# Decoder block: key stage on unnormed rows, one angle table, queries ahead of the conv, shifted copies from two queues

**Trace summary.** The page is one execution under the profiler, slowest core; times in us unless marked ns, Lnnn a source line. Parts: engine busy times, 40 slices in busy tenths (PEclk is TensorE's granted clock), DMA queues, the critical chain, the costliest instruction groups (busy, mean ns, idle before and its releaser), DMA issues.

```text
span 1825.9 us, 37832 instructions; the slowest of 8 cores (1807.2 to 1825.9 us)
## 1 busy us (share of the span) xinstructions
PE 1352.7 (74%) x12025; PEld 811.0 (44%) x12025; DVE 1200.0 (66%) x1894; ACT 982.3 (54%) x1397; POOL 448.6 (25%) x1098
## 2 busy tenths in 40 slices
PE   0577888888328876566777687898885877399988
PEld 0355666666214443122333343455454554154443
DVE  0644445444577776699999999999992565233346
ACT  2343444333226665788888887898774222152123
POOL 2111111100420000443222122222441444330245
PEclk9888999999759999689899998999997998599999
DMA  9722333222453331153323023123333876336643
GB/s 173 137 82 71 93 94 93 65 64 64 96 105 96 95 92 53 25 101 61 59 50 59 13 47 59 16 53 60 63 58 96 289 241 217 102 90 233 236 172 128
DMA packets 94621, 182.59 MB, mean 100 GB/s; under 512 B 22304, under 2 KB 51104, under 8 KB 94432
## 3 DMA queue, kind: packets, MB, share of 16 engines
q1 hardware_dynamic: 70864, 112.36, 19.8%
q0 software_dynamic: 23568, 67.81, 17.6%
HBM read 174.11 MB, written 62.46 MB: 130 GB/s over the span
## 4 chain that ended last, share of the span: by engine, by line
PE 34%; DVE 25%; issue 20%; ACT 7%; DMA 6%; SPq 5%; POOL 2%; DVEq 1%; ACTq 0%; POOLq 0%
DVE s_jnk L1325 9%; PE banks L1897 7%; SPq L694 4%; PE banks L1929 4%; PE banks L1073 4%; PE banks L774 3%; PE banks L786 3%; DVE s_jnk L1316 2%; PE banks L754 2%; DMA s_xtB<-x_own 2%; ACT s_Ab L1275 2%; PE banks L1563 2%; ACT s_Eb L1285 2%; PE banks L737 1%; DMA s_sgab<-sga_d 1%
## 5 line engine op out<-in xcount | busy, mean ns | idle before, releaser
L1325 DVE TENSOR_SCALAR_CACHE_REDUCE s_jnk<-s_sc,s_stt 128x1024 uint8<-128x1024 f32 (+11 forms) x195 | 499.2, 2609 | 33.9 <-POOL s_stt L1413 26.2
L1285 ACT ACTIVATE s_Eb<-banks 128x1024 bf16<-128x1024 f32 x272 | 279.3, 1041 | 108.4 <-PE banks L1231 104.4
L1275 ACT ACTIVATE s_Ab<-banks 128x1024 bf16<-128x1024 f32 (+1 forms) x288 | 280.4, 1012 | 3.4 <-PE banks L1205 3.4
L1228 PE MATMUL banks<-s_ident,s_msk 128*128 128x512 bf16 x544 | 174.5, 404 | 87.7 <-DVE s_msk L1335 80.8
L1231 PE MATMUL banks<-s_qTb,s_KT 128*128 128x256 bf16 x1088 | 174.4, 286 | 0.0
L1073 PE MATMUL banks<-s_wA,s_hTA 128*128 128x512 bf16 (+1 forms) x768 | 125.2, 320 | 34.0 <-DVE s_kir L1143 34.0
L1231 PEld LDWEIGHTS banks<-s_qTb,s_KT 128*128 128x128 bf16 x1088 | 111.4, 102 | 83.1 <-issue 17.0
L1410 POOL TENSOR_SCALAR s_stt<-s_stt,s_Q2tab 128x1 f32<-128x1 f32 x195 | 64.5, 331 | 340.4 <-DVE s_jnk L1325 336.7
L1245 PE MATMUL banks<-s_V,s_Eb 128*128 128x66 bf16 x2176 | 116.2, 196 | 43.1 <-ACT s_Eb L1285 39.8
L1897 PE MATMUL banks<-s_wgu,s_h2T 128*128 x608 | 142.4, 382 | 1.0 <-issue 0.9
L1245 PEld LDWEIGHTS banks<-s_V,s_Eb 128*128 128x128 bf16 x2176 | 94.4, 99 | 102.7 <-issue 94.2
(11 more groups left out here) (290 smaller groups left out, 2539.3 us busy)
## 6 DMA issues: line engine op xcount, KB each, us to landing
s_xtA<-x_full SPq DMA_DIRECT2D x32, 512.0 KB, 3.9
wgub_d<-w_gu POOLq DMA_DIRECT2D x32, 512.0 KB, 10.6
s_wgu<-wgub_d SPq DMA_DIRECT2D x32, 512.0 KB
s_xtB<-x_own SPq DMA_DIRECT2D x16, 512.0 KB, 6.7
wdb_d<-w_down POOLq DMA_DIRECT2D x16, 512.0 KB, 11.7
s_xob<-x_own SPq DMA_DIRECT2D x16, 512.0 KB, 6.3
x_d<-s_x1r SPq DMA_DIRECT2D x16, 512.0 KB
s_wd<-wdb_d SPq DMA_DIRECT2D x16, 512.0 KB
```

The source lines that it names most:

```text
L1228: e.matmul(bk[b + hg][:, 0:512].rearrange("p (a b) -> p a b", a=4), msk[p][:, kb * 128:(kb + 1) * 128], ident[:].unsqueeze(1).to_broadcast ...
L1275: e.activation(Ab[k % 6][:, :, 0:W], two_[:, :, 0:W], AF.Relu).then_inc(a_ring, 1)
L1285: e.activation(Eb[k % 3][:], pair[b // 2][:].rearrange("p (a b) -> p a b", a=8), AF.Exp, scale=ATT_SCALE).then_inc(a_ring, 1)
L1325: e.tensor_scalar(jnk[p][:, 0:L], sc[m % 3][:, 0:L], stt[p][:, 2:3], 0.0, ALU.is_ge, ALU.add, accum_out=stt[p][:, 3:4]).then_inc(v_c[p], 1)
```

**Old kernel.**

| what | value |
|---|---|
| time, median of 3 | 1822.43 us (1821.65 to 1833.94) |
| the profiled execution, its time | 1827.48 us |
| its span on the slowest core | 1825.9 us (cores 1807.2 to 1825.9) |
| PE / DVE / ACT / POOL busy | 74% / 66% / 54% / 25% |
| own stage | 0 to 483 us |
| stage change, up to the first key product | 483 to 537 us |
| key loop | 537 to 720 us |
| attention, tail, experts | 720 us to the end |

**Reference program.**

```python
h = rms_norm(x, g_mix)                       # x * rsqrt(mean(x*x) + EPS) * g
z = h @ w_in
u_conv, q, k, v, qi, ki, wi, gc, ga = split(z)
q, k, qi, ki = rope(q), rope(k), rope(qi), rope(ki)      # 8 heads of 64; ki one head
a, b = split(u_conv)
c = causal_depthwise_conv(a * sigmoid(b), w_dw, taps=31) + b_dw
y_conv = silu(layer_norm(c)) @ w_conv_out
y_attn = attention over the 256 keys that (qi, ki, wi) choose @ w_attn_out
x = x + (sigmoid(gc) * y_conv + sigmoid(ga) * y_attn) @ w_o
x = x + moe(rms_norm(x, g_ffn))              # group top-1, then expert top-2
out = rms_norm(x, g_final)
```

**Change tried.** The key stage turns rows that are only cast to bf16, and multiplies by the row scale when k, ki and v leave PSUM; Pool makes the scale. Blocks of x come in an order in which a core's own block j is at place 2j, so that one angle table, made in the own stage, serves both stages. The key weights are laid out on the host and cast in the own stage. Key buffers lie where the own stage leaves room, so that three key blocks are loaded and cast ahead of the barrier. `own_plan` puts W and Q ahead of conv and ST later. Pool's queue issues two of the four shifts.

```diff
@@ own_plan
-        plan += [("G", r, 0), ("G", r, 1), ("C", r, 0), ("C", r, 1)]
         if r + 1 < NR:
             plan += [("W", r + 1)] + [("Q", r + 1, s, h) for s in range(2) for h in range(2)]
-            plan += [("G", r, 2), ("G", r, 3), ("ST", r)]
-            plan += [("G", r, g) for g in range(4, 8)]
+            plan += [("G", r, 0), ("G", r, 1), ("C", r, 0), ("C", r, 1)]
+            plan += [("G", r, g) for g in range(2, 7)] + [("ST", r), ("G", r, 7)]
             plan += [("QT", r + 1, 0), ("QT", r + 1, 1)]
         else:
-            plan += [("G", r, g) for g in range(2, 6)] + [("ST", r), ("G", r, 6), ("G", r, 7)]
+            plan += [("G", r, g) for g in range(4)] + [("C", r, 0), ("C", r, 1)]
+            plan += [("G", r, g) for g in range(4, 8)] + [("ST", r)] + [("X", qg) for qg in range(4)]
@@ pool_own
+            for k in range(4):
+                e.dma_start(out=wA[:, 2 * k:2 * k + 2, :].rearrange("p a b -> p (a b)"),
+                            in_=wA_d[:, 2176 * k:2176 * k + 2176]).then_inc(d_wA, 16)
             for r in range(NR):
+                e.wait_ge(v_g, 4 * r + 4)
+                if r:
+                    e.wait_ge(o_rf, OAT["C", r - 1, 1] + 1)
+                for cg in range(4):
+                    for t in range(2, 4):
+                        e.dma_start(out=G4[32 * t:32 * t + 32, :, cg, 0:320 - t],
+                                    in_=gT[32 * cg:32 * cg + 32, :, t:320]).then_inc(d_g4p, 16)
@@ sp_own
-                    for t in range(4):
+                    for t in range(2):
                         e.dma_start(out=G4[32 * t:32 * t + 32, :, cg, 0:320 - t],
...
+                if r == NR - 1:
+                    e.wait_ge(o_hb, 3 * NR)
+                    for i in range(3):
+                        keys_load(e, i)
...
-            for s_ in range(2):
-                e.wait_ge(d_qs[s_], 32 * NR)
-            e.wait_ge(d_mcs, 16 * NR)
-            e.wait_ge(d_sgs, 16 * NR)
@@ act_own, after the last gate
+                    if u[0] == "G":
+                        e.wait_ge(o_rf, OAT["T", NR - 1, 2] + 1)
+                        for i_ in range(3):
+                            keys_norm(e, i_)
@@ dve_own
+                if u == ("T", 1, 0):
+                    dve_angles(e, ropeF, NB, d_posF, 0)
                 if u == ("Q", 0, 0, 0):
-                    dve_angles(e, ropeO, NS, d_posO, 0)
                     e.wait_ge(a_sin, 2)
@@ keys
+        def keys_norm(e, i):
+            e.wait_ge(d_xA[i % 3], 16 * (i // 3 + 1))
+            at_least(e, e_tp, i - 3)
+            at_least(e, a_hb, i)
+            e.activation(hb[i % 4][:], xtB[i % 3][:], AF.Square, accum_out=ssK[:, i:i + 1]).then_inc(a_sq, 1)
+            e.wait_ge(a_sq, i + 1)
+            e.activation(hb[i % 4][:], xtB[i % 3][:], AF.Copy).then_inc(a_hb, 1)
@@ pool_keys
-            e.memset(V[:], 1.0).then_inc(p_mem, 1)
+            e.memset(Vh[:, :, :, 64:66], 1.0).then_inc(p_mem, 1)
+            for i in range(NB):
+                e.wait_ge(a_sq, i + 1)
+                e.tensor_scalar(rsK[:, i:i + 1], ssK[:, i:i + 1], 1.0 / D, EPS, ALU.mult, ALU.add).then_inc(g_rm, 1)
+                e.wait_ge(g_rm, i + 1)
+                e.tensor_tensor(rsK[:, i:i + 1], rsK[:, i:i + 1], mhalf[:], ALU.pow).then_inc(v_rs, 1)
@@ pe_keys, after turn(0) and turn(1)
+                kp = pair[1 + i % 2]
+                for c0, n in ((0, 512), (512, 64)):
                     for kc in range(8):
+                        t = e.matmul(kp[:, c0:c0 + n], hTA[i % 3][:, kc, :], wA[:, kc, c0:c0 + n], start=(kc == 0), stop=(kc == 7))
+                t.then_inc(e_k, 1)
+                at_least(e, a_V, i)
+                for kc in range(8):
+                    t = e.matmul(bk[6][:, 0:512], hTA[i % 3][:, kc, :], wA[:, kc, 576:1088], start=(kc == 0), stop=(kc == 7))
+                t.then_inc(e_v, 1)
+                if i + 2 < NB:
+                    turn(i + 2)
+                if i >= 1:
+                    part2(i - 1)
@@ act_keys
             for i in range(NB):
+                if i + 3 < NB:
+                    keys_norm(e, i + 3)
...
+                e.activation(Vv[:, :, 0:64], bk[6][:, 0:512].rearrange("p (h d) -> p h d", h=8), AF.Copy,
+                             scale=rsK[:, i:i + 1]).then_inc(a_V, 1)
@@ dve_keys
+                v.did(e.scalar_tensor_tensor(ta[:].rearrange("p (h d) -> p h d", h=18), kv, rsK[:, i:i + 1],
+                                             ropeF["cos"][:, i, :].unsqueeze(1).to_broadcast([128, 18, 32]), ALU.mult, ALU.mult))
+                e.scalar_tensor_tensor(tb[:].rearrange("p (h d) -> p h d", h=18), kv, rsK[:, i:i + 1],
+                                       ropeF["sin"][:, i, :].unsqueeze(1).to_broadcast([128, 18, 32]), ALU.mult,
+                                       ALU.mult).then_inc(v_kr, 1)
...
+                v.did(e.tensor_tensor(o3[:, :, 0:32], a3[:, :, 0:32], b3[:, :, 32:64], ALU.subtract))
+                v.did(e.tensor_tensor(o3[:, :, 32:64], a3[:, :, 32:64], b3[:, :, 0:32], ALU.add))
+                if i + 2 < NB:
+                    keep(i + 2)
+                v.hold()
+                e.tensor_copy(kr_[:, 576:640], kr_[:, 512:576]).then_inc(v_kir, 1)
```

More of the change, by code:

```diff
@@ L272, in build_nc @@
         A0 = MH.at
[L274 to L282, removed]
+        mU = Mem(TOP - 46144, TOP)
+        wA = sb("wA1", [128, 8, 1088], BF16, mU)
+        cosF = sb("cosF", [128, NB, 32], F32, mU)
+        sinF = sb("sinF", [128, NB, 32], F32, mU)
+        xtB = [sb("xtB%d" % i, [128, D], F32, mU) for i in range(3)]
+        xt_at = mU.at
+        mc_s = sb("mc_s", [128, 2, 8, 128], BF16, mU)
+        sga_s = sb("sga_s", [128, 2, 8, 128], BF16, mU)
+        m2 = Mem(A0, TOP - 46144)
         cs_at = m2.at
@@ L285, in build_nc @@
         csq = sb("csq", [128, 4, 256], F32, m2)
+        G4 = sb("G4", [128, 4, 4, 320], BF16, m2)
         mR = Mem(cs_at, m2.at)
[L287 to L290, removed]
+        tR = {n: sb("own_" + n, [128, NB, 32], t, mR) for n, t in (("ang", F32), ("tmp", F32), ("ki", I32), ("kf", F32))}
+        ropeF = dict(cos=cosF, sin=sinF, pi=sb("posiF", [128, NB], I32, m2), pf=sb("posfF", [128, NB], F32, m2),
+                     iv=sb("ivF", [128, 32], F32, m2), **tR)
         wq = sb("wq", [128, 8, 1032], BF16, m2)
@@ L314, in build_nc @@
         mean = sb("mean", [128, 256], F32, m2)
-        msq = sb("msq", [128, 256], F32, m2)
-        rstd = sb("rstd", [128, 256], F32, m2)
+        msq, rstd = cs1, cs2
         snT = sb("snT", [128, 4, 256], BF16, m2)
         sgc = sb("sgc", [128, 2, 8, 128], F32, m2)
-        mc_s = sb("mc_s", [128, 2, 8, 128], BF16, m2)
-        sga_s = sb("sga_s", [128, 2, 8, 128], BF16, m2)
+        x5 = sgc[:].rearrange("p a b c -> p (a b c)")
+        xtP = [xtB[i][:] for i in range(3)] + [x5[:, 0:1024], x5[:, 1024:2048], nc.alloc_sbuf_tensor_at("s_xt5", [128, D], F32, offset=xt_at)[:]]
         mA = Mem(A0, TOP)
@@ L333, in build_nc @@
         kiT = sb("kiT", [128, S], BF16, mK)
[L334 to L344, removed]
+        m1 = Mem(mK.at, TOP - 46144)
+        hTA = [sb("hTA%d" % i, [128, 8, 128], BF16, m1) for i in range(3)]
+        kr = two("kr", [128, 640], BF16, m1)
+        kA = two("kA", [128, 576], F32, m1)
+        kB = two("kB", [128, 576], F32, m1)
         m3 = Mem(mK.at, TOP)
@@ L420, in build_nc @@
         d_identb = sem("d_identb")
-        d_posO, d_posF = sem("d_pos_own"), sem("d_pos_full")
+        d_posF = sem("d_pos_full")
         d_wq, d_wu_, d_wgate, d_wga, d_wco, d_cv = (sem("d_w_q"), sem("d_w_u"), sem("d_w_conv_gate"), sem("d_w_attn_gate"),
                                                     sem("d_wco"), sem("d_conv"))
-        d_xB = [sem("d_x_own%d" % i) for i in range(3)]
-        d_xA = [sem("d_x_full%d" % i) for i in range(2)]
+        d_xB = [sem("d_x_own%d" % i) for i in range(6)]
+        d_xA = [sem("d_x_full%d" % i) for i in range(3)]
         d_wA = sem("d_w_keys")
@@ L486, in stage_end @@
             eng.wait_ge(s_stage, 5 * k)
[L489 to L514, removed]
         def sp_angles(e, b, pos_d, s):
@@ L660, in load @@
                 r, k = t // 3, t % 3
-                at_least(e, o_hb, t - 2)
+                at_least(e, o_hb, t - 2 if t >= 6 else 0)
                 if k == 2:
-                    e.dma_start(out=xtB[t % 3][0:64, :], in_=x_halo[64 * r:64 * r + 64, :]).then_inc(d_xB[t % 3], 16)
+                    e.dma_start(out=xt(t)[0:64, :], in_=x_halo[64 * r:64 * r + 64, :]).then_inc(d_xB[t % 3 if t >= 6 else t], 16)
                 else:
-                    e.dma_start(out=xtB[t % 3][:], in_=x_own[(2 * r + k) * 128:(2 * r + k + 1) * 128, :]).then_inc(d_xB[t % 3], 16)
-            for t in range(3):
-                load(t)
+                    e.dma_start(out=xt(t)[:], in_=x_own[(2 * r + k) * 128:(2 * r + k + 1) * 128, :]).then_inc(d_xB[t % 3 if t >= 6 else t], 16)
+            load(0)
+            load(1)
+            sp_angles(e, ropeF, pos_full, d_posF)
```

(217 more changed lines are left out.)

91 lines of the change are left out of this document (32 added, 59 removed).

**Effect.** The kernel now needs 8.3% less time.

The changed kernel takes 1673.13 us (median of 4, 1672.68 to 1674.04) against 1822.04 us before: a ratio of 0.917, 95% interval 0.914 to 0.921, or 149 us off. Executions in which the cores of one die show a lower granted clock and the time is some per cent longer are left out of every ratio and reading in this document (one of the run with the queries behind the conv, two of the filled wait, one of the narrow fill, and three of the kernel before beside them).

The account below looks back on a forecast made before the run. The change acts on the first 720 us, with TensorE's own work expected to bound the key loop. Stage change 52, key loop 27 and own rounds 35 sum to 114 us off 1822: 1708 us, range 1685 to 1738.

Parts of the forecast that it names:

- Stage change: Between own-block rounds and key loop, 483 to 537 us: an estimated 4 us is left, about 52 us saved.
- Own rounds: Own-block rounds: nearly all of conv's 50.5 us wait for shifted copies goes, less some losses; 35 us saved.
- The start: Start of the kernel: even, as the angle table is twice as long but starts earlier.
- the later statistics and the last round: Own rounds: loss taken back for statistics meeting the round's end and ACT norming key rows before the last silu; unsized.
- Queries ahead and the split: Own rounds: four query products before conv and copy issue on two queues end nearly all of the 50.5 us wait.
- Key loop: Key loop: a block falls from 5.64 to 4.8 us, bound by TensorE's own work; 27 us saved over 32 blocks.
- The other side: Slower, some 1845 us, if table and copies delay, key loop stays and stage change is partly won; slower had chance 0.02.

Follow-up runs that it names:

- the filled wait: Kernel before with 40 products of 320 columns that nobody reads put on TensorE ahead of each round's conv: ratio 0.992 to the kernel before.
- the narrow fill: Kernel before with Pool's fill of V cut to the two spare columns of each head: 1810.07 us, one run.

**Why the direction was right and the size too small.**

The change took 149 us off, from 1822 to 1673 us; the forecast was 114 off, 1708 us, with 1685 as its lower bound, so the time fell below the range. Main cause: three stretches ahead of the attention lost 51.4, 55.0 and 41.1 us in the traces, 147.5 together (the two traced executions differ by 154). All three were forecast to shrink, by 114 us in all. Of the 33 us more, 14 came in the key loop, 10 in the own rounds and 7 ahead of the first conv, so two terms of the sum failed, own rounds and key loop, and the third was off by 3 us.

- **Stage change: forecast about 52 us off, measured 55.0** (59.0 to 4.0 us between the last product of the own stage and the first key product). Right. With Pool's fill of V alone cut to the columns that are read, 15.7 of them came off. How the other 39 divide over the angle table, the key weights and the norms was not tried; in the trace DVE's two passes of the table follow each other to 527 us, and the norms of the first rows follow them.
- **Own rounds: forecast 35 us off, measured 44.7. This term failed.** It was reckoned as the wait for the shifted copies alone, 50.5 us, less some losses. The wait went by 39.4 us. Left out was what the wait did to the clock: behind some 6 us of idle the granted clock averaged 0.62 through the conv, and its 1024 products took 46.6 us; they now take 32.2. With the idle time of the kernel before filled by products that nobody reads, and the same transfers under way, they took 31.5 us and the kernel 14 us less (10 to 18). So some 14 us of the gain are clock. The loss that the forecast did take back, for the later statistics and the last round, is there: Y waits 24.8 us for ACT in place of 7.5. By the windows the 44.7 us are 30.6 of idle time and 17.5 of busy time in the seven rounds from the first to the last conv, less 3.4 from there to the last product of Y.
- **The start: forecast even, measured 6.7 us off** up to the first conv, which makes the 51.4 us of the first stretch. It could have been more: the gated conv input of round 0 (gT) was ready 14.5 us earlier, but its shifted copies landed 20.5 us behind it in place of 12.8.
- **Queries ahead and the split: forecast to end nearly all of the wait together.** Right for the rounds behind round 0, where 0.9 us of wait are left; round 0 keeps 10.2. The two do not count alike for the wait: with the queries put back behind the conv it is 34.2 us, with all copies on one queue 13.8, with both 60.3. By the ratios to the kernel before, the kernel lost 35, 18 and 65 us by these. With both undone the own stage ended 14 us later than before the change.
- **Key loop: forecast 27 us off, measured 41.1. This term failed too.** The forecast set 4.8 us a block, from 4.6 for TensorE's own work and a margin. The 4.6 was the old period of 5.64 less the idle 1.07: from a batch's first product to the end of the last transpose. Behind an idle stretch that is what the work takes; without one the next batch starts ahead of that end, in the kernel after at 505.37 with the last transpose ending at 505.53, and 4.57 less 0.16 is the 4.41 us at which one block now follows the other. TensorE is busy for 140.19 of 141.20 us. The 0.39 us below 4.8 make 12 of the 14 us over 32 blocks.
- **What closed the key loop.** The forecast named two waits, for the doubled index key and for the next hTA, and more buffers and wider DVE passes as the cure. It was the index key alone, whose product had a single PSUM bank; the changed kernel alternates between two PSUM pairs for k and ki. With that wait moved behind the k and v products in the kernel before, a block fell from 5.64 to 4.54 us, the key loop by 34 us and the kernel by 33 (28 to 39). The timeline had it: the next hTA was written by 601.7 us, during the batch at hand. What the wider passes and the third buffer bring beyond that is at most the remaining 7 us of the stretch.
- **The other side,** a longer table that holds up the first queries and late copies from Pool's queue: the table did not, and Pool's 64 issues took 550 ns at the median, SyncE's 617. Late copies came in round 0 alone, and with all 16 on SyncE's queue they were late there as well, 18.5 us behind the last gT.

**What to carry to other kernels.**

Price a wait of TensorE twice: the idle time, and the products behind it at the lower clock, 14 us beside 39 here. A span that is read behind an idle stretch overstates the period of the loop without it: 4.57 us against 4.41. Before adding buffers or merging passes to a loop, find the one semaphore that closes it and which buffer it guards; here one wait in the wrong place was worth 34 us. Where one consumer waits for many small copies, put independent work in front of it first and then split the issue over two queues: without the work in front 35 us were lost, without the split 18.

**What the runs showed of the hardware.**

- **An idle wait slows what follows it.** Conv products of 256 columns took 417 to 420 ns behind 5.5 us of idle and 272 to 273 ns behind unread products, with the same copies, loads and stores under way (DMA share 0.84 and 0.81 in the 6.5 us from the conv's start). The Trainium skill, in TensorE: Matmul & The Clock Gate, section What's actually happening, says that "the default state is throttled, and activity releases the throttle"; the run with the filled wait agrees.
- **A fill on Pool holds a DVE pass.** A cast of 128x1024 int32 to f32 takes 0.69 us; with Pool's fill of 14.23 us beside it, it took 16.87 us and ended 0.55 us behind the fill, on four cores of the kernel before. On the other four a TENSOR_SCALAR of the same size took 14.7 to 15.3 us in place of 0.69 and ended 0.55 us behind the fill too. All 24 cores of the three traced kernels with the whole fill have exactly one such pass. With a fill of 0.60 us the cast took 1.14 at most. The Trainium skill, in SBUF — State Buffer, section SBUF: two separate sides, tells of a port pair that DVE and GpSimd share as an exclusive lock, held for a whole instruction by whichever starts first. The holding agrees. The order does not, by the records: the cast's began 2.08 us ahead of the fill's (490.13 and 492.21), and still the cast was the one that waited; Pool was issuing transfers in between. With the narrow fill the same cast was over, at 491.54, before the fill's record began at 492.69. What it waited for ahead of 492.21 stays open.
